# Scores of two heads from both row halves, norm factors from 32-column diagonals, and a reordered residual split

**Profiler page.** The page is one execution under the profiler, slowest core; times in us unless marked ns, Lnnn a source line. Parts: engine busy times, 40 slices in busy tenths (PEclk is TensorE's granted clock), DMA queues, the critical chain, the costliest instruction groups (busy, mean ns, idle before and its releaser), DMA issues.

```text
span 325.7 us, 4893 instructions; the slowest of 8 cores (316.5 to 325.7 us)
## 1 busy us (share of the span) xinstructions
PE 310.4 (95%) x1826; PEld 262.3 (81%) x1826; DVE 256.8 (79%) x376; ACT 206.5 (63%) x272; POOL 25.8 (8%) x30
## 2 busy tenths in 40 slices
PE   6999989999999999999989999999799999999991
PEld 5787889998998898978879764577688888888981
DVE  1699996467637679696778997979899898999965
ACT  3799472238816887467457325478487878877861
POOL 0000100000000000100124803400000000000002
PEclk9999999999999999999968999999799999999998
DMA  6999954219999988999942999999999999999801
GB/s 154 279 295 331 344 187 173 66 23 272 238 165 313 252 268 250 311 220 340 328 154 64 278 296 328 342 329 336 321 317 327 342 337 334 294 330 333 321 2 64
DMA packets 26834, 83.53 MB, mean 257 GB/s; under 512 B 3483, under 2 KB 6939, under 8 KB 26812
## 3 DMA queue, kind: packets, MB, share of 16 engines
q1 hardware_dynamic: 26668, 83.10, 81.8%
q10 hardware_dynamic: 144, 0.13, 0.1%
HBM read 82.14 MB, written 1.08 MB: 256 GB/s over the span
## 4 chain that ended last, share of the span: by engine, by line
PE 61%; DVE 19%; DMA 12%; issue 3%; ACT 2%; POOL 1%; SPq 1%; DVEq 0%; POOLq 0%; ACTq 0%
PE banks L511 14%; PE banks L512 14%; PE banks L513 13%; DMA w_raw<-in_w 9%; DVE w_lo L954 8%; DMA x_raw<-in_xT 3%; PE banks L505 3%; PE banks L506 3%; PE banks L504 3%; DVE sqacc L991 2%; DVE features L1005 2%; PE banks L785 1%; PE banks L867 1%; PE banks L657 1%; PE banks L658 1%
## 5 line engine op out<-in xcount | busy, mean ns | idle before, releaser
L954 DVE TENSOR_TENSOR w_lo<-w_raw,w_hi 128x1024 fp32r<-128x1024 f32 x104 | 126.6, 1249 | 21.8 <-ACT w_hi L1405 21.4
L1405 ACT ACTIVATE w_hi<-w_raw 128x1024 fp32r<-128x1024 f32 x104 | 108.1, 1059 | 50.0 <-PE banks L513 21.6
L511 PE MATMUL banks<-w_hi,features 128*128 128x512 f32 (+1 forms) x296 | 107.8, 364 | 2.2 <-DVE features L1332 1.9
L512 PE MATMUL banks<-w_lo,features 128*128 128x512 f32 (+1 forms) x296 | 104.8, 354 | 0.0
L513 PE MATMUL banks<-w_hi,features 128*128 128x512 f32 (+1 forms) x296 | 104.4, 353 | 0.0
L511 PEld LDWEIGHTS banks<-w_hi,features 128*128 128x128 f32 x296 | 56.1, 190 | 13.0 <-DVE features L1332 2.3
L513 PEld LDWEIGHTS banks<-w_hi,features 128*128 128x128 f32 x296 | 56.1, 189 | 8.1
L512 PEld LDWEIGHTS banks<-w_lo,features 128*128 128x128 f32 x296 | 56.1, 190 | 7.5 <-issue 0.7
L1405 ACT ACTIVATE w_hi<-w_more 128x1024 fp32r<-128x1024 f32 x18 | 18.8, 1059 | 8.8 <-DMA w_more<-in_w 6.1
L504 PE MATMUL banks<-features,w_hi 128*128 128x320 f32 (+2 forms) x80 | 24.4, 305 | 0.0
L505 PE MATMUL banks<-features,w_lo 128*128 128x320 f32 (+2 forms) x80 | 24.3, 304 | 0.0
(11 more groups left out here) (233 smaller groups left out, 435.4 us busy)
## 6 DMA issues: line engine op xcount, KB each, us to landing
w_raw<-in_w SPq DMA_DIRECT2D x109, 512.0 KB, 10.2
w_more<-in_w SPq DMA_DIRECT2D x19, 512.0 KB, 10.4
x_raw<-in_xT SPq DMA_DIRECT2D x7, 512.0 KB, 10.8
tail<-in_w SPq DMA_DIRECT2D x6, 512.0 KB, 10.4
rs_b<-in_w SPq DMA_DIRECT2D x6, 512.0 KB, 10.8
w_raw<-in_w SPq DMA_DIRECT2D x7, 128.0 KB, 9.3
x_raw<-in_xT SPq DMA_DIRECT2D x2, 256.0 KB, 4.8
bias<-dist_scratch_near SPq DMA_DIRECT2D x4, 128.0 KB, 6.2
```

The costliest lines, as they stand in the source:

```text
L511: pe.matmul(dst, act(0), w_hi[:, s, c], start=first, stop=False)
L512: pe.matmul(dst, act(0), w_lo[:, s, c], start=False, stop=False)
L954: dve.tensor_tensor(w_lo[:, s, :], raw_at(u), w_hi[:, s, :].bitcast(F32), ALU.subtract).then_inc(w_lo_done, 1)
L1405: act.activation(w_hi[:, s, :], raw_at(u), ACT.Copy).then_inc(w_hi_done, 1)
```

**Old kernel.**

- time, median of 3 (lowest to highest): 329.04 us (327.02 to 329.18)
- the profiled execution's own time, and its span: 327.47 us, 325.7 us
- spans of the 8 cores: 316.5 to 325.7 us
- TensorE matmuls busy: 310.4 us, 95%
- VectorE busy: 256.8 us, 79%
- ScalarE busy: 206.5 us, 63%
- read from HBM: 82.14 MB, 256 GB/s over the span
- mean granted TensorE clock of the slowest core: 0.980

**Computes.**

```
h = rmsnorm(x, norm_mix_g);  z = h @ w_in         # (1024, 1024) @ (1024, 7680)
y_a = gmlp_spatial_gate(a_u, a_v, ...) @ w_a_out
y_b = (b_b * causal_short_conv(b_c * b_x, b_conv)) @ w_b_out
# attention: 3 groups of 4 heads of 64, (window, dilation) = (128,1), (512,4), (2048,16),
#   scores = q k / 8 + bias of the distance, softmax over the window,
#   the groups mixed by their softmax denominators
y_c = dilated_mixture(c_q, c_k, c_v, rel_bias) @ w_c_out
y_d = multiscale_pool(d_z, d_w, d_scale) @ w_d_out
x = x + (sigmoid(gates) * (y_a, y_b, y_c, y_d)).sum() @ w_o
x = x + square(relu(rmsnorm(x, norm_ff_g) @ w_ff1)) @ w_ff2   # hidden width 4096
return rmsnorm(x, final_g)                                     # all float32
```

**Patch.** Five things, in this order in the diff. The scores of two heads, whose queries and keys lie in partitions 0 to 63 and 64 to 127, are computed in alternating matmuls, so S_1 moves ahead of branch A, S_3 ahead of PT_1; D.0 gets bank 5 instead of 7. The sums of squares are made as four groups of 32 output rows with 32 columns of ones, each group over its own columns, so that one multiplication with a 32-column pattern and one reduction pick the factors in place of ten gathers. The diagonals are 32 columns wide, and eight matmuls of 32 rows, in four row groups with a bank each, spread them; VectorE copies them out in two instructions. One weight split of VectorE moves behind the diagonals; ScalarE makes the copies of the turned values (v2T) ahead of the root instead of behind the queries. In the feed-forward part the second residual is split ahead of the split of unit F_0.1, on both engines.

```
 # TensorE: sums of squares
+dst = take("sums", gathered_set, 1)
+rows = [slice(STEP * g, STEP * g + STEP) for g in range(4)]
+for g in range(4):
+    before_own = sqacc[:, OWN - P:].rearrange("p (b r i) -> p r b i", b=2, r=RES)[:, g]
+    pe.matmul(dst[rows[g], 0:R_V2 * STEP], ones[:, 0:STEP], before_own, start=True, stop=True)
+for g in range(4):
+    mm = pe.matmul(dst[rows[g], R_V2 * STEP:R_ALL * STEP], ones[:, 0:STEP], rows_in(sqacc[:], g), ...)
-for h in range(2):
-    mm = pe.matmul(take("sums", gathered_set, 1, h), ones[:], sqacc[:, h * HALF:(h + 1) * HALF], ...)
 # TensorE: factors spread over the partitions
-    for i in range(2):
-        mm = pe.matmul(dst, ones_r[:], diag[:, i, h * HALF:(h + 1) * HALF], start=i == 0, stop=i == 1)
+for i in range(2):
+    for g in range(4):
+        mm = pe.matmul(dsts[g][:, 0:WIDTH], ones_r[rows[g], :], diag[rows[g], i]..., start=i == 0, stop=i == 1)
 # TensorE: scores(blk) in place of scores(h)
+for i, rows in enumerate(head_rows):
+    pe.matmul(s[i][:, G0:G0 + 256], qT[rows, 0, blk, :], kT0[rows, blk, :], start=True, stop=True)
+for i, rows in enumerate(head_rows):
+    pe.matmul(s[i][:, G1_OWN:G1_OWN + P], qT[rows, 1, blk, :], natural(kT1[rows, blk, K1_TOKENS - P:]), ...)
+for r in range(4):
+    mms = [pe.matmul(s[i][c, G1:G1 + P], qT[rows, 1, blk, c], residue(kT1[rows, blk, :], r, 0, 4), ...)
+           for i, rows in enumerate(head_rows)]
 # VectorE
-for i in range(R_ALL):
-    ins = gather(i, psum[:, first:first + WIN], inv)
+dve.tensor_tensor(picked[:], psum[...R_ALL * STEP], col[:, C_PLACE:C_PLACE + STEP]..., ALU.mult)
+link(dve.tensor_reduce(out=inv, in_=picked[:], op=ALU.add, axis=mybir.AxisListType.X))
 variance(0, inv, var)
-low(SLOTS + 1)
 norm_factor(0, ...)
-for i in range(R_V2, R_ALL):        # 8 tensor_scalar, then 8 scalar_tensor_tensor
+dve.tensor_tensor(diag[:, 0], in_block, by_row, ALU.mult).then_inc(diag_hi, 1)
+link(dve.tensor_tensor(factors[:], in_block, by_row, ALU.mult))
+dve.tensor_tensor(diag[:, 1], factors[:], diag[:, 0].bitcast(F32), ALU.subtract).then_inc(diag_set, 1)
+low(SLOTS + 1)
 # ScalarE
-refill("V2")
+reached(act, "V2")
+high(SLOTS)
+act.wait_ge(sq_ready, KT)
+for blk in range(2):                # four copies, before behind queries(2)
+    for h in range(2):
+        act.activation(v2T[:, blk, :]..., bank(2 * blk + h)..., ACT.Copy).then_inc(v2T_set, 1)
+root(0, rs_steps[:, 0, :], rs_steps[:, 1, :])
+high(SLOTS + 1)
 ...
 # VectorE, feed-forward (ScalarE alike, with residual_high)
 if kind == "X":
     residual_low(1)
+    refill("F_0.1")
 ...
     refill(marks_[0])
+    if step == ("F", 0, 0):
+        continue
```

More of the change, by code:

```diff
@@ L109 @@
           "K0.0", "K0", *parts("Q_0", 2), *parts("Q_1", 2), "stats", *gate_parts(2, 0), "qT", "PT2", "V0", "PV2", *gate_parts(2, 1),
-          "S_0", *parts("A", 4), "S_1", "PT_0", "D.0", "D", "PV_0", "S_2", "PT_1", "Bc.0", "Bc", "PV_1", "S_3", "PT_2",
+          "S_0", "S_1", *parts("A", 4), "PT_0", "D.0", "D", "PV_0", "S_2", "S_3", "PT_1", "Bc.0", "Bc", "PV_1", "PT_2",
           "Bx.0", "Bx", "PV_2", "PT_3", "Bb.0", "Bb", "G3_0.0", "PV_3", "G3_0.1", "BbT", *gate_parts(3, 0)[2:], "Y0_0", "Y1_0", *gate_parts(3, 1)[:1], "Dm", "sv",
@@ L154 @@
 Y_ORDER = [(0, 0), (1, 0), (0, 1), (0, 2), (0, 3), (1, 1), (1, 2), (1, 3)]
-BANK = {"sums": 4, "Q_2": 6, "K1_00": 7, "K1_01": 4, "rs_b": 5, "qT_2": 3, "K1_10": 0, "K1_11": 1, "QK": 2, "S2": 4,
+BANK = {"sums": 4, "Q_2": 6, "K1_00": 7, "K1_01": 4, "rs_b": (2, 3, 5, 6), "qT_2": 1, "K1_10": 0, "K1_11": 1, "QK": 2, "S2": 4,
         "dist_0": 0, "dist_1": 1, "dist_2": 2, "G0_0": 3, "G0_1": 4, "V2T_0": 0, "V2T_1": 1, "V2T_2": 2, "V2T_3": 0, "V1_00": 5, "V1_01": 6, "V1_10": 7, "V1_11": 1,
@@ L159 @@
         "Q_1": 4, "stats": 5, "G2_0": 6, "qT_0": 7, "qT_1": 0, "PT2_0": 1, "PT2_1": 2, "V0": 3, "PV2": 5, "G2_1": 4}
-BANK |= {"S_0": 0, "S_1": 1, "S_2": 2, "S_3": 3, "PT": 4, "O": 6, "A": 7, "D.0": 7, "D": 0, "Bc.0": 7, "Bc": 1, "Bx.0": 7, "Bx": 0,
+BANK |= {"S_0": 0, "S_1": 1, "S_2": 2, "S_3": 3, "PT": 4, "O": 6, "A": 7, "D.0": 5, "D": 0, "Bc.0": 7, "Bc": 1, "Bx.0": 7, "Bx": 0,
          "Bb": 7, "BbT": 1, "G3_0": 2, "sv": 3,
@@ L197, in build @@
             ("v0", 7168, [P, 2, WIDTH], F32), ("o2", 7680, [P, WIDTH], F32), ("v2T", 5888, [P, 2, WIN], F32), ("tail", 0, [P, 8192], F32))
-        squares, diag, dist_sb, onehot_sb, onehot_r, bias, bias2, v1T, w_more = area(
-            "bias_area", 3584, ("squares", 0, [P, 2, WIN], F32), ("diag", 0, [P, 2, WIN], F32R),
+        squares, picked, factors, diag, dist_sb, onehot_sb, onehot_r, bias, bias2, v1T, w_more = area(
+            "bias_area", 3584, ("squares", 0, [P, 2, WIN], F32), ("picked", 0, [P, R_ALL, STEP], F32), ("factors", 512, [P, 2, RES, STEP], F32), ("diag", 768, [P, 2, 2, RES, STEP], F32R),
             ("dist_sb", 1024, [P, 3, DIST], F32), ("onehot_sb", 2304, [BUCKETS + 1, 3, DIST], F32), ("onehot_r", 2304, [BUCKETS + 1, 3, DIST], F32R),
@@ L310, in residue, with rows_in @@
             return ap[:, first * P:last * P].rearrange("p (g r i) -> p r g i", r=RES, i=STEP)[:, r]
+        def rows_in(ap, g):
+            return ap.rearrange("p (h b r i) -> p b r h i", h=2, b=BLOCKS // 2, r=RES)[:, g]
         def rows_of(ap, i):
@@ L544, in _ @@
             pe.wait_ge(consts_set, 1)
-            for h in range(2):
-                mm = pe.matmul(take("sums", gathered_set, 1, h), ones[:], sqacc[:, h * HALF:(h + 1) * HALF], start=True, stop=True)
+            dst = take("sums", gathered_set, 1)
[4 more added lines that the diff above has]
+            for g in range(4):
+                mm = pe.matmul(dst[rows[g], R_V2 * STEP:R_ALL * STEP], ones[:, 0:STEP], rows_in(sqacc[:], g), start=True, stop=True)
             done(mm, "sums")
@@ L607, in _ @@
             pe.wait_ge(diag_set, 1)
-            for h in range(2):
-                dst = take("rs_b", rs_set, 1, h)
-                for i in range(2):
-                    mm = pe.matmul(dst, ones_r[:], diag[:, i, h * HALF:(h + 1) * HALF], start=i == 0, stop=i == 1)
+            dsts = [take_bank(b, rs_set, 1) for b in BANK["rs_b"]]
+            for i in range(2):
+                for g in range(4):
+                    mm = pe.matmul(dsts[g][:, 0:WIDTH], ones_r[rows[g], :], diag[rows[g], i].rearrange("p a b c -> p (a b c)"), start=i == 0, stop=i == 1)
             done(mm, "rs_b")
@@ L737, in _, with scores @@
             gate(2, 1)
[L739 to L744, removed]
+            def scores(blk):
+                head_rows = [slice(DH * i, DH * i + DH) for i in range(2)]
+                s = [take(f"S_{2 * blk + i}", p_ready, 2 * blk + i + 1) for i in range(2)]
+                for i, rows in enumerate(head_rows):
+                    pe.matmul(s[i][:, G0:G0 + 256], qT[rows, 0, blk, :], kT0[rows, blk, :], start=True, stop=True)
+                for i, rows in enumerate(head_rows):
+                    pe.matmul(s[i][:, G1_OWN:G1_OWN + P], qT[rows, 1, blk, :], natural(kT1[rows, blk, K1_TOKENS - P:]), start=True, stop=True)
                 for r in range(4):
                     c = slice(32 * r, 32 * r + 32)
-                    mm = pe.matmul(s[c, G1:G1 + P], q(1, c), residue(kT1[rows, blk, :], r, 0, 4), start=True, stop=True)
-                done(mm, f"S_{h}")
+                    mms = [pe.matmul(s[i][c, G1:G1 + P], qT[rows, 1, blk, c], residue(kT1[rows, blk, :], r, 0, 4), start=True, stop=True)
+                           for i, rows in enumerate(head_rows)]
+                for i, mm in enumerate(mms):
+                    done(mm, f"S_{2 * blk + i}")
             def turn(h):
@@ L793, in _ @@
             own_columns("A", a_set, 1)
-            scores(1)
             turn(0)
@@ L800, in _ @@
             weighted(0)
-            scores(2)
+            scores(1)
             turn(1)
@@ L804, in _ @@
             weighted(1)
-            scores(3)
             turn(2)
@@ L1018, in _ @@
             first = BANK["sums"] * HALF
-            def gather(i, along, res):
-                return dve.tensor_tensor_reduce(out=chunks(squares[:, i // KT, tile_cols(i % KT)], i), in0=rows_of(along, i), in1=chunks(ident[:], i), scale=1.0, scalar=0.0,
-                                                op0=ALU.mult, op1=ALU.add, accum_out=res[:, i:i + 1])
-            for i in range(R_ALL):
-                ins = gather(i, psum[:, first:first + WIN], inv)
-            ins.then_inc(gathered_set, 1)
+            dve.tensor_tensor(picked[:], psum[:, first:first + R_ALL * STEP].rearrange("p (a b) -> p a b", b=STEP), col[:, C_PLACE:C_PLACE + STEP].unsqueeze(1).to_broadcast([P, R_ALL, STEP]), ALU.mult).then_inc(gathered_set, 1)
             dve.wait_ge(gathered_set, 1)
+            link(dve.tensor_reduce(out=inv, in_=picked[:], op=ALU.add, axis=mybir.AxisListType.X))
             variance(0, inv, var)
-            low(SLOTS + 1)
             norm_factor(0, (var, root_, inv, rsc[:, 0:R_ALL]), rsc[:, 0:R_ALL]).then_inc(rsc_set, 1)
@@ L1033, in _ @@
```

(26 more changed lines are left out.)

**Forecast.** The prediction took TensorE, busy 95% of the span, to bound the kernel. Its terms, 1.0 + 0.8 + 0.2 + 2.0 + 1.1 = 5.1 us, less 0.6 us for returning waits, gave 329.0 - 4.5 = 324.5 us, range 321.8 to 327.6 us.

**Outcome.** New time over old: 0.988, so faster.

| | before | after |
|---|---|---|
| time, median of 4 (lowest to highest) | 328.03 us (325.87 to 329.18) | 321.89 us (320.03 to 323.12) |
| ratio of comparable runs | | 0.988, 95% interval 0.983 to 0.993 |
| profiled execution's own time, and its span | 327.47 us, 325.7 us | 321.13 us, 319.4 us |
| spans of the 8 cores, and their mean | 316.5 to 325.7 us, 320.0 us | 314.9 to 319.4 us, 317.3 us |
| TensorE, VectorE busy (slowest core) | 310.4, 256.8 us | 303.5, 252.2 us |

What follows compares the result with a forecast made beforehand.

Steps and rivals of the forecast that it cites:

- The norm factors: Input's norm factors: no wait for the diagonals, a shorter product and shorter sums, 2.0 us saved in all.
- the wait for the diagonals: Norm factors: VectorE has the diagonals ready before TensorE asks, so TensorE's wait of 1.0 us goes.
- their product: Norm factors: the diagonals' product, 1.20 us, becomes eight matmuls in four row groups; if these overlap, some 0.8 us goes.
- the sums: Norm factors: the sums of squares take less, but TensorE then waits for the weights behind them, so 0.2 us counted.
- The scores: Attention part: two heads' matmuls overlap in the row halves, 2.8 us of four heads' 5.7 us go; 2.0 us counted.
- a longer wait for VectorE: Product with the values: the 1.1 us wait for VectorE's copy grows, so of 2.8 us only 2.0 us were counted.
- The residual: Feed-forward part: one split of 1.1 us moves behind the second residual's, so 1.1 us of TensorE's 1.9 us wait go.
- The sum: Whole kernel: terms sum to 5.1 us, less 0.6 us for waits that come back, so 4.5 us off 329.0 us.

**Why the prediction was right in its direction, near in its size, and wrong about the scores.**

**The main cause.** The kernel became faster because TensorE reaches the work behind the input's norm factors 2.2 us sooner. With the norm factors' part of the change alone, the mean span of cores 0 to 3 fell from 320.1 to 317.6 us; that and the reordered residual together gave 317.0 us, and the paired scores added nothing to it.

**The norm factors, forecast 2.0 us: right, with the terms sized otherwise.** The forecast was that the wait for the diagonals goes (1.0 us), that their product loses 0.8 us and the sums 0.2 us. VectorE now makes the diagonals with three instructions of 0.42 us where sixteen took 3.8 us, and picks the factors with two of 0.5 us where ten took 2.1 us; they are ready 3.4 us before TensorE asks. The wait for the diagonals was 0.2 to 2.7 us by core, mean 1.0 us, and is gone, though two cores wait 0.5 and 1.4 us for ScalarE's scaled queries just behind instead. The product went from 1.04 to 0.44 us, 0.6 us less. The sums went from 1.3 us to 0.7 us until the next projection starts (core 1 in both traces), 0.6 us less and not 0.2 us: the weights behind them were there in time. Core 0 of before, with the wait of 2.7 us, had 3.4 us at the lower of the clock's two levels (1.2 in place of 2.4 GHz) behind it, which is some 0.2 us of the mean. These shares are read from the two traces; no run takes these parts one by one.

**The scores, forecast 2.0 us of a possible 2.8: wrong.** The step that failed is the size of what comes back: I let only 0.8 us return as a longer wait for VectorE. That the two row halves overlap was right, a pair takes 1.4 to 1.5 us like one head before. But VectorE's own sequence in this part, from the first head's maximum to the last copy of turned scores, already filled the time that TensorE took, and it stayed as long (26.5 us in both traces on core 3, beginning 2.9 us after TensorE's first scores). Before:

```profile
145.13 0.75 DVE L1168 CUSTOM_DVE_ANT_0 banks<-banks,bias,far_own 128x512 f32<-128x512 f32 x1
...
170.93 0.68 DVE L1175 COPY late<-banks 128x512 f32<-128x512 f32 x1
```

Its timeline on core 3 after, with the same two instructions (L1174, the last L1181), shows why TensorE waits until 152.5 us for the first copy (L1181), although it had turned these scores some 5 us earlier:

```profile
142.95 0.75 DVE L1174 CUSTOM_DVE_ANT_0 banks<-banks,bias,far_own 128x512 f32<-128x512 f32 x1
...
145.94 3.50 DVE L965 TENSOR_TENSOR w_lo<-w_raw,w_hi 128x1024 fp32r<-128x1024 f32 x3 [2.18 <-ACT w_hi L1414]
150.02 1.23 DVE L965 TENSOR_TENSOR w_lo<-w_raw,w_hi 128x1024 fp32r<-128x1024 f32 x1 [0.59 <-ACT w_hi L1414]
151.17 0.75 DVE L1174 CUSTOM_DVE_ANT_0 banks<-banks,bias,far_own 128x512 f32<-128x512 f32 x1
...
151.84 0.68 DVE L1181 COPY late<-banks 128x512 f32<-128x512 f32 x1
...
168.81 0.68 DVE L1181 COPY late<-banks 128x512 f32<-128x512 f32 x1
```

VectorE waits for ScalarE's high parts, and ScalarE for VectorE's maximum before its exponential, so the two pass the pace to each other:

```profile
143.79 1.21 ACT L1539 ACTIVATE late<-banks,neg_max 128x512 f32<-128x512 f32 x1 [2.02 <-DVE neg_max L1174]
...
144.85 2.95 ACT L1414 ACTIVATE w_hi<-w_raw 128x1024 fp32r<-128x1024 f32 x3
```

The second head's maximum stands behind the splits of A in that order, so scores made earlier aren't used earlier. TensorE saved 2.8 us and waited 2.2 us or more on every core. On core 3, counted from one instruction's start to the next, the scores went from 5.7 to 2.9 us and the places of the two waits became 1.4 and 1.5 us longer, so all of the 2.8 us came back: the stretch from the first scores to the last product with the values was 32.6 us before and after. The mean of the eight cores rose by 0.8 us all the same, and the clock accounts for that. Four cores of the kernel after (0, 1, 2 and 6) were at the lower level for 3.4 or 6.8 us behind these waits (core 0 was granted 0.77 from 164 to 176 us, core 3 1.00), one core of before for 6.9 us; averaged over the cores, half of that time is 1.3 us after and 0.4 us before. With the pairing of the scores alone the mean span fell by 0.4 us, within its error. With twelve weight splits made over half of their columns only on both engines, that stretch took 30.3 us with pairs and 32.5 us without, and the time was 329.25 us against 332.21 us on the same chip: the gain is there once VectorE and ScalarE have room.

I saw the wait of 1.1 us for VectorE's copy on the slowest core and took it for the whole of the matter. On most cores TensorE didn't wait there at all, which I read as room; it only meant that TensorE was no faster than VectorE.

**The residual, forecast 1.1 us: right about the wait, and in its total with some luck.** The wait fell from 1.9 to 0.7 us on every core, and the reordered split alone took 1.1 us off the mean span of cores 0 to 3 (each of the two means has an error of some 0.4 us). But what the shorter wait gave was not 1.1 us. From the last branch product to the end, the cores of before that kept the full clock behind this wait took 117.0 to 117.2 us, and the kernel after took 116.6 to 117.1 us, mean 116.8 us: 0.5 us came back as a wait for the first squared features, and the lower clock at the very end of the span set in about 1 us earlier. Of the 0.9 us by which the mean of all cores fell there (117.7 to 116.8 us) the rest is the clock. Cores 1, 2 and 4 of before were granted 0.91 from 215 to 235 us, with 3.4 us at the lower level behind the wait of 1.9 us, and took 118.6 to 118.9 us; none of the kernel after was below 1.00 there. Neither the wait that came back nor the clock was forecast.

**The sum.** The forecast of 4.5 us (324.5 us) lay near the 3.9 us that the ratio of 0.988 makes of 329.0 us. The measured 321.89 us is 2.6 us below the forecast, and within its range by 0.1 us; against the cores' mean span, 2.8 to 3.1 us, the forecast is too large by about the scores' term. That term brought nothing, while the slowest core gained more than the mean; that the two nearly cancel is luck. The slowest core went from 325.7 to 319.4 us in the profiles. Of these 6.3 us, 3.1 us lie ahead of the first product of the queries with the turned keys and 2.3 us behind the last branch product, where the slowest core of before had one of the stretches at the lower clock. In the attention part both slowest cores had one, 6.9 us long before and 6.8 us after. How often the slowest core of a run has such stretches was not measured, so that part of the result stays open.

**What to carry to other kernels.**

Where TensorE shows no waits, look how long the other engines' own sequences in that stretch are before counting a shorter matmul as a gain: if VectorE is busy 11.4 of 12 us, as here (core 3 before, 160 to 172 us), room on TensorE turns into waits, and on some cores a stretch at the lower clock followed them. A factor that is picked or spread with a diagonal needs only as many columns as the pattern has; making it 32 wide with a repeated pattern turned 26 small VectorE instructions into five and let TensorE's part run in four groups at once. When a step on the path queues behind weight splits of the same engine, move the splits whose units are used latest, and look at the step that now stands behind them: here it began to wait 0.5 us.

**What the runs showed of the hardware.**

- Matmuls of 64 rows in the two row halves, each pair writing banks of its own, overlap fully in float32: two heads took 1.45 us where one took 1.42 us.
- Short waits had effects that differed by core in the same run. With the pairing alone, one core waited 1.9 us in all and kept a clock of 1.00; another waited 3.0 us in three pieces of at most 1.1 us and was granted 0.81 over the next 18 us, of which 6.8 us were at half the full clock and cost 3.4 us, more than the waits. The one wait of 1.8 or 1.9 us for the second residual was followed by 3.4 us at the lower level on three of the eight cores of the kernel before and by none on the other five. Why the cores differ was not found.
